# Low parts of U chunks made by GpSimd, and fewer U chunks multiplied unsplit

## The diff under test

GpSimd subtracts the high part from the raw one for every second chunk from 6 to 40 of U, and for every third from 43 to 124. The chunks between the former (7 to 41, every second) are unsplit, 18 in all where there were 30. The picks are transposed five chunks later, the gates start five chunks later at slightly closer steps, and ScalarE scales one batch of three instead of two. TensorE waits for VectorE's or GpSimd's count, whichever makes the chunk's low part.

```diff
-PICKS = 33
+PICKS = 38
-GATES = [36 + 5 * b // 2 for b in range(BATCHES)]
+GATES = [41 + 19 * b // 8 for b in range(BATCHES)]
-WHOLE = [...] + list(range(C_U + SEARCH + 4, C_U + SEARCH + 34))
+WHOLE = [...] + list(range(C_U + SEARCH + 5, C_U + SEARCH + 40, 2))
+BY_POOL = list(range(C_U + SEARCH + 4, C_U + SEARCH + 40, 2)) + list(range(C_U + SEARCH + 41, C_U + 126, 3))
...
+            self.low.append(len([x for x in range(i + 1) if x not in WHOLE and (x in BY_POOL) == (i in BY_POOL)]))
...
     def scaled_by_act(b):
-        return b % 3 != 2
+        return b % 3 == 0
...
             pool.dma_start(sub[:, :, :], A["subkeys"]).then_inc(sub_in, 16)
+            for i in BY_POOL:
+                pool.wait_ge(hi_made, ring.made[i])
+                nc.gpsimd.tensor_tensor(lo(i), raw(i), hi(i).bitcast(F32), ALU.subtract).then_inc(lo_pool, 1)
...
+            def parts_of(c):
+                pe.wait_ge(lo_pool if c in BY_POOL else lo_made, ring.low[c])
...
-                    pe.wait_ge(lo_made, ring.made[c])
+                    parts_of(c)
...
-                elif i == SEARCH + 24:
+                elif i == SEARCH + 28:
                     act.wait_ge(cv_found, 1)
...
-                    if i in WHOLE:
+                    if i in WHOLE or i in BY_POOL:
                         continue
                     dve.wait_ge(hi_made, ring.made[i])
                     nc.vector.tensor_tensor(lo(i), raw(i), hi(i).bitcast(F32),
```

More of the change, by code:

```diff
@@ L64 @@
 SEARCH = 2
-PICKS = 33
+PICKS = 38
 BATCH = 4
 BATCHES = P // BATCH
-GATES = [36 + 5 * b // 2 for b in range(BATCHES)]
+GATES = [41 + 19 * b // 8 for b in range(BATCHES)]
 COEFS = 120
-WHOLE = [C_ATTN + x for x in (0, 1, 4, 5)] + [C_OUT + x for x in (4, 5, 6, 7)] + list(range(C_U + SEARCH + 4, C_U + SEARCH + 34))
+WHOLE = [C_ATTN + x for x in (0, 1, 4, 5)] + [C_OUT + x for x in (4, 5, 6, 7)] + list(range(C_U + SEARCH + 5, C_U + SEARCH + 40, 2))
+BY_POOL = list(range(C_U + SEARCH + 4, C_U + SEARCH + 40, 2)) + list(range(C_U + SEARCH + 41, C_U + 126, 3))
 BATCHES = P // BATCH
@@ L88, in __init__ @@
         self.raw, self.hi, self.lo, self.landed, self.made = [], [], [], [], []
-        self.raw_before, self.parts_before = [], []
+        self.raw_before, self.parts_before, self.low = [], [], []
         last, loads = dict(LENT), {}
@@ L285, in encoder_block @@
     raw_in = [sem(f"raw_in{j}") for j in range(SLOTS)]
-    hi_made, lo_made, used = sem("hi_made"), sem("lo_made"), sem("used")
+    hi_made, lo_made, lo_pool, used = sem("hi_made"), sem("lo_made"), sem("lo_pool"), sem("used")
     first_in, rope_in, mask_in, param_in = sem("first_in"), sem("rope_in"), sem("mask_in"), sem("param_in")
```

## What the kernel has to compute

```python
q = (tb @ wq).reshape(128, 8, 2, 128)
s = einsum('thpc,hpnc->thpn', q, subkeys)        # 2 x 128 scores a head
sv, si = top_k(s, 16)
cand = sv[:, :, 0, :, None] + sv[:, :, 1, None, :]
cv, ci = top_k(cand.reshape(128, 8, 256), 16)    # 16 of 256 pairs
e = i1 * 128 + i2                                # expert numbers from si and ci
gate = softmax(cv)
act = gelu(einsum('td,thkd->thk', tb, u_tab[e]))
out = einsum('thk,thkd->td', gate * act, v_tab[e])
```

## Baseline

| What | us |
|---|---|
| Median of three runs | 892.48 |
| The profiled execution, device time | 889.32 |
| Its span on the slowest core | 887.5 |
| Busy: TensorE / VectorE / ScalarE / GpSimd | 827.8 / 700.8 / 571.3 / 20.3 |
| Low parts on VectorE, 314 of them | 374.9 |
| High parts on ScalarE, 314 of them | 323.5 |
| TensorE's idle time before the transposes of the picks | 1.57 |

### One profiled run, no edit

One profiled execution on the slowest core, in us unless ns is written; L12 is line 12 of the kernel. 1 busy time (PEld: TensorE's weight loads), 2 busy tenths in 40 slices (PEclk: granted clock), 3 DMA queues, 4 the chain that ended last, 5 costly groups with the idle time before them and its releaser, 6 DMA issues.

```text
span 887.5 us, 11145 instructions; the slowest of 8 cores (882.3 to 887.5 us)
## 1 busy us (share of the span) xinstructions
PE 827.8 (93%) x3951; PEld 649.6 (73%) x3951; DVE 700.8 (79%) x1139; ACT 571.3 (64%) x934; POOL 20.3 (2%) x41
## 2 busy tenths in 40 slices
PE   2799999899999998999799999999999999999996
PEld 2588786788887866776584468888888777777774
DVE  4886212777777637986869999999999989998997
ACT  2763313555677849664570269998997777777773
POOL 1012000000000020000000000000000000000000
PEclk9999999999999999999899999999999999999999
DMA  8823303335202039589879999999999999999994
GB/s 252 275 72 52 95 1 106 132 119 147 91 1 96 0 113 270 169 248 333 292 237 312 302 287 315 307 302 310 303 310 319 340 319 340 319 340 321 337 319 176
DMA packets 55063, 199.16 MB, mean 224 GB/s; under 512 B 6386, under 2 KB 6546, under 8 KB 54880
## 3 DMA queue, kind: packets, MB, share of 16 engines
q1 hardware_dynamic: 51984, 188.31, 65.7%
q0 software_dynamic: 3024, 10.14, 4.7%
HBM read 197.89 MB, written 0.52 MB: 224 GB/s over the span
## 4 chain that ended last, share of the span: by engine, by line
PE 58%; DMA 16%; DVE 12%; issue 10%; ACT 1%; SPq 1%; POOL 1%; DVEq 0%; POOLq 0%
PE ps L470 16%; PE ps L472 15%; PE ps L471 15%; DMA raw<-in_v 12%; PE ps L774 3%; DVE part L1176 3%; DMA raw<-in_weights 3%; PE ps L538 2%; DMA sub<-in_subkeys 1%; ACT part L852 1%; PE ps L641 1%; PE ps L587 1%; PE ps L540 1%; PE ps L520 1%; PE ps L598 1%
## 5 line engine op out<-in xcount | busy, mean ns | idle before, releaser
L1176 DVE TENSOR_TENSOR part<-raw,part 128x1024 fp32r<-128x1024 f32 x314 | 374.9, 1219 | 56.7 <-ACT part L852 54.7
L852 ACT ACTIVATE part<-raw 128x1024 fp32r<-128x1024 f32 x314 | 323.5, 1055 | 60.9 <-DMA raw<-in_v 38.1
L470 PE MATMUL ps<-part,hT 128*128 128x512 f32 (+1 forms) x352 | 144.0, 409 | 4.6 <-DVE part L1176 3.2
L472 PE MATMUL ps<-part,hT 128*128 128x512 f32 (+1 forms) x352 | 140.8, 400 | 0.0
L471 PE MATMUL ps<-part,hT 128*128 128x512 f32 (+1 forms) x352 | 140.4, 399 | 0.0
L470 PE MATMUL ps<-part,c_hi 128*128 128x512 f32 x256 | 103.3, 403 | 8.2 <-DVE c_lo L1605 7.7
L471 PE MATMUL ps<-part,c_hi 128*128 128x512 f32 x256 | 100.0, 391 | 0.0
L472 PE MATMUL ps<-part,c_lo 128*128 128x512 f32 x256 | 99.9, 390 | 0.0
L470 PE MATMUL ps<-part,h1T_hi 128*128 128x512 f32 x228 | 93.3, 409 | 1.6 <-DMA sub<-in_subkeys 1.6
L472 PE MATMUL ps<-part,h1T_lo 128*128 128x512 f32 x228 | 89.5, 392 | 0.0
L471 PE MATMUL ps<-part,h1T_hi 128*128 128x512 f32 x228 | 89.4, 392 | 0.0
(11 more groups left out here) (248 smaller groups left out, 1085.6 us busy)
## 6 DMA issues: line engine op xcount, KB each, us to landing
raw<-in_u SPq DMA_DIRECT2D x128, 512.0 KB, 5.5
raw<-in_v SPq DMA_DIRECT2D x128, 512.0 KB, 11.3
raw<-in_weights SPq DMA_DIRECT2D x96, 512.0 KB, 7.2
xin<-in_x POOLq DMA_DIRECT2D x6, 512.0 KB, 4.0
xin<-in_x SPq DMA_DIRECT2D x2, 512.0 KB, 9.1
qk_bias<-in_qk_bias POOLq DMA_DIRECT2D x2, 512.0 KB, 10.8
tg<-in_gate_bias POOLq DMA_DIRECT2D x4, 256.0 KB, 6.4
sub<-in_subkeys POOLq DMA_DIRECT2D x1, 1024.0 KB, 10.8
```

The source lines that it names most:

```text
L470: nc.tensor.matmul(dst, w_hi, x_hi, start=first, stop=False)
L472: return nc.tensor.matmul(dst, w_lo, x_hi, start=False, stop=last)
L852: nc.scalar.activation(hi(i), raw(i), ACT.Copy).then_inc(hi_made, 1)
L1176: nc.vector.tensor_tensor(lo(i), raw(i), hi(i).bitcast(F32), ALU.subtract).then_inc(lo_made, 1)
```

## Measured

The edit cost 4.1% of the run time.

The kernel became slower. Four runs after the change gave 924.93, 927.88, 928.19 and 931.02 us; the ratio to the kernel before is 1.0413, with a 95% interval of 1.0349 to 1.0476. Four runs of the kernel before gave 889.94, 892.48, 914.3 and 950.7 us; the ratio leaves the disturbed ones of them out, as do those of the experiments.

A forecast was written before the change was run, and what follows sets the result against it. TensorE was taken to set the pace in the U stretch; 4.3 us from fewer unsplit chunks and perhaps some of the 1.57 us wait take 4 to 6 us off. Predicted 889 us, with 882 to 915 holding 8 times in 10.

The forecast's parts named there:

- the gain on TensorE: U stretch: twelve chunks go from unsplit to split, 4.3 us less, and the 1.57 us wait for picks may shrink.
- the two terms: U stretch: 12 x 0.36 = 4.3 us from split chunks, plus a possibly shorter 1.57 us wait for the picks.
- it fits, with 0.7 us over: Gated chunks: per three, 4.5 us of VectorE fits within 5.2 us of TensorE, if GpSimd's work costs VectorE nothing.
- unchanged in itself: Search: VectorE's search keeps its time and has ended when TensorE reaches the picks' later place, about 2.6 us later.
- the rival that came true: U stretch: GpSimd's 2.4 us subtraction blocks VectorE's two-operand work, 25 times 1.7 us, near 928 us; slower by over 2%: 0.23.
- half-overlapped operations: U stretch: GpSimd's and VectorE's operations likely overlap by half, so some of the 928 us rival's loss, not the whole.

## Afterwards

### Why the prediction was wrong

**The main cause.** GpSimd's two-operand subtractions and VectorE's two-operand, scaling and casting operations kept each other waiting. With the subtraction cut from 1024 to 32 columns and all waits, places and matmuls kept, the kernel took 889.12 us (ratio 0.9957) where the change as made took 928.04 (1.0413); 46 subtractions of the same size added to the kernel before, into a tile that nothing reads, took it to 940.92 us (1.0527). The Trainium skill, SBUF — State Buffer, section Who interferes with whom, says that a VectorE instruction with two SBUF inputs contends with a GpSimd instruction that reads SBUF. The traces agree: the search's two-operand steps went from 2.29 to 4.35 us, its one-operand reduction stayed at 2.285. Which port or lock inside the chip does this was not separated: GpSimd both read and wrote SBUF in every run.

**Right: the gain on TensorE.** The forecast was 12 chunks times 0.36 us, 4.3 us, and up to 1.6 us from a shorter wait for the picks. With GpSimd's subtraction cut to 32 columns the U stretch took 207.2 us instead of 211.9, a gain of 4.7 us, and TensorE did not wait for the picks. So the saving was there, and the two terms together were right to about 1 us.

**Wrong: "it fits, with 0.7 us over".** For each three gated chunks, those during which the table of gates is built, the prediction counted 4.5 us of VectorE's own work against 5.2 us of TensorE and let GpSimd's work run beside it at no cost. This is the step that failed. The own work was even overrated: with the subtraction cut to 32 columns VectorE was busy for 113.65 of 144 us. But GpSimd's operation of 2.45 us came mostly on top. In the gated chunks VectorE's groups held (784 - 344) x 84 = 37 us (scaling), (940 - 692) x 32 = 8 us (one-hot tiles) and (1328 - 1223) x 54 = 6 us (low parts) more than with the cut subtraction, 51 us for 27 operations of GpSimd, 1.9 us for each, and VectorE was busy for 160.43 of 167 us. On the slowest core TensorE then waited 12.9 us for scaled tiles, and the loads fell from 307 to 256 GB/s.

**Wrong: the search left "unchanged in itself".** TensorE was to reach the later place of the picks 2.6 us later than before and find the search done. On the slowest core five long two-operand steps took 2.0 to 2.2 us more each, and TensorE waited 7.2 us and ran its next unsplit chunk in 3.43 instead of 1.72 us. With GpSimd making low parts in the search stretch alone the kernel took 897.95 us, ratio 1.0038: about 7 us more than with the subtraction cut to 32 columns, so the search ate the gain, and the later chunks made the loss.

**Underrated: the rival that came true.** The prediction named this very collision, priced it at 928 us, and gave a slower kernel a chance of 0.23, on the ground that half-overlapped operations were likely. Such operations were the smaller part: of the 260 operations of VectorE that were lengthened on the eight cores, 205 were longer by 2.0 us and more, nearly the whole of one of GpSimd's. That the sum met the result is partly luck: it put 1.7 us on each of 25 groups of three chunks, 42.5 us, and nothing on the search, where the runs show about 26 us for the later chunks (28 operations at 0.9 us of the kernel's time) and about 7 us for the search.

**Not the cause.** Scaling on VectorE: with ScalarE's share restored the kernel still took 925.94 us (1.0333). Late low parts: TensorE waited 2.7 us for them on the slowest core, 1.6 to 6.7 us on the others. The lower granted clock: in the gated chunks core 0 had a mean of 0.82 and core 4 of 0.97, and their U stretches took 243.6 and 246.4 us, with VectorE busy for 162.0 and 160.4 of 167 us; and with ScalarE's share of the scaling restored all eight cores were at 0.96 to 0.98, and the loss stayed. Why four of the cores ran at 0.82 in the change's profile stays open.

### What to carry to other kernels

An idle GpSimd is no free helper for a VectorE that streams two-operand work: add the durations of the two engines instead of running them side by side, and see whether the sum still fits. In the gated chunks here VectorE's own 113.65 us and 27 x 2.45 us of GpSimd make 180 us for a stretch of 144 us; it took 167 us. If the sum doesn't fit, leave the helper idle, or give it work beside steps that keep their times. In this kernel those were the reduction and the steps that find and replace the largest values, but not the casts; such a placement was not tried. A quick test is to add the helper's operations with nothing waiting for them, or to cut them to a sliver with all waits kept: either shows what their presence costs.

### What the runs showed of the hardware

- Who stands still changes within a few us. GpSimd's subtraction of 2.34 us at its shortest took up to 7.55 us; one that took 6.62 us began 4.30 us before VectorE's run of two-operand operations ended, and was done 2.32 us after it. VectorE's scaling of 0.34 us took up to 2.51 us.
- Two operands are not what it takes. The scaling operation has one tile as its operand and two columns as scalars, and was held up as well, from a mean of 339 ns before the change to 784; a cast of 128x256 went from 0.29 us to as much as 2.36 us. The reduction (2.285 us) and the steps that find and replace the largest values (0.27 to 0.43 us) kept their times on all eight cores, with GpSimd at work beside most of them.
- GpSimd's subtraction of 128x1024 took 2.45 us at the median, twice VectorE's 1.22 us; cut to 32 columns it took 0.28 us. The Trainium skill, GPSIMD Engine Reference, section 4.1 Engine selection, says about twice as slow for two inputs; this trace agrees.
